# Other places for a batch's weighted sum over cached rows in a twelve-step attention loop

### What is the reference?

```python
def mla_attend(q, k, c_kv, mask, w_uv):
    s = jnp.einsum('bqhe,bkhe->bhqk', q, k).astype(jnp.float32) * ATTN_SCALE
    s = jnp.where(mask, s, -jnp.inf)
    p = jax.nn.softmax(s, axis=-1).astype(c_kv.dtype)
    o_lat = jnp.einsum('bhqk,bkc->bqhc', p, c_kv)
    return jnp.einsum('bqhc,chv->bqhv', o_lat, w_uv)

def mla_sample(...):
    def one(args):
        pt, q_seq, c_new, r_new = args
        lat = jnp.concatenate([cache_kv_latent[layer, pt].reshape(past, B_KV_LORA).astype(c_new.dtype), c_new], axis=0)
        kr = jnp.concatenate([cache_k_rope[layer, pt].reshape(past, B_ROPE).astype(r_new.dtype), r_new], axis=0)
        k = mla_keys(lat, kr, w_uk, g_kn, g_kr)
        return mla_attend(q_seq[None], k[None], lat[None], mask, w_uv)[0]
    o = lax.map(one, (page_table, q, c_kv_new, k_rope_new))
```

### What was edited?

In the list of SyncE the loads of later pages (`ahead`) stand in front of the first four value rows for pair 1, instead of behind them. On TensorE the first half of `values` goes from step 7 to step 8, behind the denominators, and the second half from step 10 to step 9. VectorE's scaling of the result goes from step 11 to step 10.

```diff
                     def batch(b, post, last):
                         for i in range(PR):
+                            if not last or i == 0:
+                                ahead(b, i + 3)
                             if post and i == 1:
                                 for j in range(4):
                                     value_rows(b - 1, j)
-                            if not last or i == 0:
-                                ahead(b, i + 3)
                             if post and i == 2:
                                 for j in range(4, NPG):
                                     value_rows(b - 1, j)
...
                             if post and G == 5:
                                 spread(b - 1)
-                            if post and G == 7:
-                                values(b - 1, 0, 4)
                             if post and G == 8:
                                 denominators(b - 1)
-                            if post and G == 10:
+                                values(b - 1, 0, 4)
+                            if post and G == 9:
                                 values(b - 1, 4, NJ)
                             if post and G == 11:
                                 turn_out(b - 1)
...
                             if post and G == 9:
                                 inverse(b - 1)
-                            if post and G == 11:
+                            if post and G == 10:
                                 out(b - 1)
```

### What did one profiled run look like?

How to read it: one execution, slowest core, us unless ns; L and a number is a source line. 1 busy time by engine, 2 the same in 40 slices (tenths; PEclk the granted TensorE clock), 3 DMA queues, 4 the chain that set the end, 5 groups by cost and what they waited for, 6 DMA issues and landing times. The chain is left out here.

```text
span 2854.0 us, 54132 instructions
## 1 busy us (share of the span) xinstructions
PE 2759.2 (97%) x19274; PEld 2617.2 (92%) x19274; DVE 1629.4 (57%) x2705; ACT 1299.1 (46%) x2332; POOL 403.7 (14%) x763
## 2 busy tenths in 40 slices
PE   8998699999999978999999999999999999999999
PEld 7865599998999968999999999999999999999999
DVE  5455766666666652555554444445677654676744
ACT  5536555655556542444453333334444433444433
POOL 0100533433334310000000000013000100000000
PEclk9999899999999989999999999999999999999999
DMA  6624112121222156565657555555555456555464
GB/s 197 230 68 108 31 33 61 48 61 51 60 63 51 52 197 187 152 186 180 188 163 211 163 162 165 167 172 175 163 163 169 146 162 185 163 166 164 144 182 128
DMA packets 696853, 393.54 MB, mean 138 GB/s; under 512 B 65240, under 2 KB 679330, under 8 KB 695720
## 3 DMA queue, kind: packets, MB, share of 16 engines
q1 hardware_dynamic: 684456, 378.64, 45.2%
q10 hardware_dynamic: 11824, 11.50, 1.2%
q0 software_dynamic: 368, 0.81, 0.1%
HBM read 368.13 MB, written 22.75 MB: 137 GB/s over the span
## 5 line engine op out<-in xcount | busy, mean ns | idle before, releaser
L288 DVE TENSOR_TENSOR w_lo_b<-stage,w_hi_b 128x2048 fp32r<-128x2048 f32 (+1 forms) x289 | 619.0, 2142 | 409.1 <-ACT w_hi_b L281 409.0
L281 ACT ACTIVATE w_hi_b<-stage 128x2048 fp32r<-128x2048 f32 (+1 forms) x289 | 518.0, 1792 | 587.2 <-PE bank L305 536.9
L300 PE MATMUL bank<-xnH,w_hi_b 128*128 128x288 f32 x2784 | 757.6, 299 | 19.4 <-DMA xnL<-xnL_scratch 11.8
L301 PE MATMUL bank<-xnL,w_hi_b 128*128 128x288 f32 x2784 | 752.0, 297 | 0.0
L300 PEld LDWEIGHTS bank<-xnH,w_hi_b 128*128 128x128 f32 x2784 | 525.3, 189 | 29.3 <-issue 28.6
L301 PEld LDWEIGHTS bank<-xnL,w_hi_b 128*128 128x128 f32 x2784 | 525.1, 189 | 0.3
L1649 PE MATMUL bank<-uk_all,lat 128*128 128x384 f32 (+1 forms) x1280 | 423.1, 331 | 30.9 <-ACT su L1854 15.7
L1651 PE MATMUL bank<-uk_all,lat 128*128 128x384 f32 (+1 forms) x1280 | 413.3, 323 | 0.0
L305 PE MATMUL bank<-xnH,w_lo_b 128*128 128x288 f32 x2784 | 396.5, 295 | 0.0
L305 PEld LDWEIGHTS bank<-xnH,w_lo_b 128*128 128x128 f32 x2784 | 378.1, 188 | 0.0
L1650 PE MATMUL bank<-uk_all,lat 128*128 128x384 f32 (+1 forms) x960 | 305.7, 318 | 0.0
(11 more groups left out here) (514 smaller groups left out, 3734.7 us busy)
## 6 DMA issues: line engine op xcount, KB each, us to landing
stage<-in_w_in_dram SPq DMA_DIRECT2D x88, 1024.0 KB, 5.2
stage<-in_w_up_dram SPq DMA_DIRECT2D x88, 1024.0 KB, 5.3
stage<-in_w_down_dram SPq DMA_DIRECT2D x64, 704.0 KB, 4.5
raw<-in_cache_kv_latent_dram SPq DMA_DIRECT2D x256, 64.0 KB, 1.8
stage<-in_w_branch_a_dram SPq DMA_DIRECT2D x16, 1024.0 KB, 5.5
stage<-in_w_branch_b_dram SPq DMA_DIRECT2D x16, 1024.0 KB, 5.4
stage<-in_w_out_dram SPq DMA_DIRECT2D x16, 1024.0 KB, 5.5
vals<-in_cache_kv_latent_dram SPq DMA_DIRECT2D x60, 256.0 KB, 2.9
```

The lines of the kernel that those rows point to most:

```text
L281: act.activation(h, a, ACT.Copy).then_inc(w_hi, 1)
L288: dve.tensor_tensor(lo, a, h.bitcast(F32), ALU.subtract).then_inc(w_lo, 1)
L300: pe.matmul(out, hi, xH(k), start=first and k == 0, stop=False)
L301: pe.matmul(out, hi, xL(k), start=False, stop=False)
```

### How long did it take before?

| | |
|---|---|
| median of 3 runs | 2859.22 us (2856.18 to 2859.57) |
| profiled execution: own time, span | 2856.18 us, 2854.0 us |
| busy in the span: TensorE matmul, weight load | 97%, 92% |
| VectorE, ScalarE, GpSimd | 57%, 46%, 14% |
| mean granted TensorE clock | 0.989 |
| TensorE busy from 560 to 652 us (one batch of the middle) | 91.38 of 92 us |

### Faster or slower?

The kernel now needs 1.4% more time.

| | before | after |
|---|---|---|
| median | 2858.39 us (4 runs, 2856.18 to 2859.57) | 2897.15 us (4 runs, 2896.62 to 2898.66) |
| span of the profiled execution | 2854.0 us | 2895.7 us |
| mean granted TensorE clock | 0.989 | 0.985 |

The change made the kernel slower, by a ratio of 1.0138 (95% interval 1.0119 to 1.0155), or 38.8 us between the medians.

A forecast was written before the change was run, and what follows sets the result against it. TensorE was taken to bound the stage, busy nearly all of a batch. Six batches at 6.8 us (5.8 for the place, 1 for the clock) gave 41 us, less about 1 us for scaling: 2899 us, range 2883 to 2914.

The forecast's parts named there:

- The mechanism: Second half in step 9: TensorE reaches value rows before their late-issued loads land, idles, then follows the loads one by one.
- The forecast wait: TensorE at the second half's new place in step 9: idle nearly 5 us until the value loads arrive.
- The cost per batch: Second half moved to step 9: 6.8 us lost in each of batches 1 to 6, 41 us in all.
- the place alone: Second half in step 9 instead of 10: values and the products between end at 677.3 instead of 671.5, 5.8 us later.
- The slowed clock: TensorE after its pause in step 9: clock about 0.63, up to 2.6 us lost, put at 1 us a batch.
- The first and the last batch: Batch loop: no loss there, as the first has no remainder and the last loads nothing ahead at pair 2.
- The first half in step 8: First half of the value matmuls in its new step: finds its rows landed; no cost given.
- The earlier scaling: VectorE's scaling of the result, one step earlier: saves about 1 us, since the turn hardly waited for it.
- The other end: Squares and loads run ahead, step 9 finds its rows: small value-row and scaled-result waits go, some 6 us, 2853; faster 0.04.

### Why was the prediction right, and where its terms were off?

**The main cause.** The change moved the second half of the sum over the cached rows from step 10 to step 9, and its four loads stayed where they were in SyncE's list: behind two rotary loads that wait for ScalarE's squares in step 9. TensorE reached the rows' place before their loads were issued, stood about 4 us in each of six batches, and then followed the loads one by one. That single move, made alone in the kernel before, took 2896.6 us against 2859.4; the changed kernel without it took 2860.4; and the changed kernel with these four loads issued ahead of the rotary ones took 2852.9.

**The mechanism and the forecast** (TensorE waits for loads that are issued late; about 40 us more, 2899) held: 2897.15 us. The forecast wait of nearly 5 us was 3.9 to 4.5 us ahead of the first page. In the batch it was worked out on, TensorE was to be done with the values 11.3 us after the two rotary loads' issue; measured were 11.32 us (686.82 against 675.50).

Here a wait of the issuing engine held back what stood behind it in its list. In the kernel after, the value loads' own buffers were free once the first half's matmuls had ended at 669.5; the loads went out at 677.86, 2.36 us behind the start of the rotary loads, as in the kernel before, and they went out in step 8 once the rotary loads no longer stood in front. The Trainium skill, "DMA: Bandwidth & Descriptors", section "Anatomy of one DMA — SWDGE (gpsimd) path", says of DMAs on GpSimd's path that DMA engines don't wait on semaphores and that any such wait happens on the issuing sequencer before dispatch. The traces agree with that for these loads, which SyncE issues.

**The cost per batch** was put at 6.8 us and measured at 6.58 on the mean. That they come so close is in part luck, as two of the terms were off and nearly cancelled:

- The batch that the sum was read from was not a typical one. There the second half took 4.55 us before, waits on its loads included; the mean of the six batches was 3.52. The rows of its last page landed 4.2 us after their load's issue, the longest of the 60 value loads, whose median is 2.9. In this batch the change cost 5.78 us (10.33 less 4.55), the slower clock included, just what the sum gave for the place alone (5.8); in the other five it cost 6.48 to 7.36 us.
- The slowed clock was put at 1 us a batch, from a restart elsewhere in which 7 us ran at a mean of 0.63. Here the clock did fall to 0.50, in the batch shown for 3 us, but in those 3 us TensorE was taking pages as they landed, 1.2 to 1.4 us apart. From the last page's weight load to the next product it took 2.33 us (684.49 to 686.82), where before, at full clock, the same work took 2.00 us (669.42 to 671.42): about 0.3 us, not 1. Over the six batches this stretch took 2.00 to 2.84 us, mean 2.26, so the mean loss is about 0.3 us too. The two weight loads of the kernel before:

```profile
669.42 0.19 PEld L1761 LDWEIGHTS bank<-vals,sc_s 128*64 128x64 f32 x2 [0.98 <-DMA vals<-in_cache_kv_latent_dram]
...
671.42 0.19 PEld L1649 LDWEIGHTS bank<-uk_all,lat 128*128 128x128 f32 x1 [0.81 <-issue]
```

The Trainium skill, "TensorE: Matmul & The Clock Gate", section "HAM oscillation — how this bites in real kernels", describes just this pattern, a DMA wait between bursts of matmuls after which TensorE runs at half rate, and the trace agrees (1.00 before the wait, 0.50 behind it). That section of the Trainium skill counts half of the throttled time as lost, which would be about 1.5 us in this batch as an estimate. The trace shows 0.3: the weight loads of the last three pages each waited for a landing, so the loads set the pace then and not the matmuls.

**The first and the last batch** were left out of the sum, since the one has no remainder and the other issues no loads ahead for the pair in question. With the second half moved alone the trace shows six waits in the loop, as counted.

**The first half in step 8** was expected to find its rows landed, and did: its matmuls take 1.94 us before and 1.92 us after, with no wait for a load. With the second half and the scaling put back, what is left of the change, the first half's place and the order of the loads, is worth nothing that can be measured (ratio 1.0005, 0.9996 to 1.0015).

**The earlier scaling** was put at 1 us saved, and no run shows it: with the second half moved alone, the scaling in its old place, the kernel took 2896.6 us, with all of the change 2897.2. The one wait of the turn for the scaled result that the trace of the kernel before shows between 395 and 1085 us, 1.11 us, stands at 1083.76, behind the loop, where the change doesn't reach. It is still 1.1 us in the kernel with the loads issued ahead of the rotary ones.

**The other end**, 2853 us if step 9 found its rows, came out in its total: once the loads were issued in time the kernel took 2852.9 us. Its parts did so only for the waits on value rows, which fell from 5.2 to 0.2 us; the wait for the scaled result stayed. What failed in that branch was its condition: squares and loads don't run ahead of TensorE. ScalarE comes to the squares of step 9 only behind its eviction of product `p6` of that step (the first line here, from the timeline of the kernel before), and the rotary loads go out at 659.33:

```profile
658.51 0.41 ACT L1854 ACTIVATE su<-bank 128x288 f32<-128x288 f32 x1
658.82 0.25 ACT L1897 ACTIVATE sqr_n<-rows_r 128x64 f32<-128x64 f32 x1
...
659.05 0.24 ACT L1897 ACTIVATE sqr_n<-rows_r 128x64 f32<-128x64 f32 x1
```

### What carries over to other kernels?

When a consumer is moved earlier, look up where the issue of its loads stands in the issuing engine's list, and what the loads in front of it wait for: in this kernel a load was as late as the wait ahead of it in SyncE's list, though it didn't need that wait itself. If the consumer then overtakes the issue, move the load with it; here the change lost 38.8 us with the loads left behind, and gained 6.5 us over the kernel before with the loads moved too. And read a term from all iterations of a loop before multiplying it: one batch showed 4.55 us where the mean was 3.52.

### What did the runs show that was not expected?

The 1.2 GHz level cost little where it fell on matmuls that waited for their data anyway: 3 us at 0.50 in the batch shown cost about 0.3 us. With the value loads issued in time the stretch from the product ahead of the second half to the one behind it takes 2.86 us on average against 3.52 before; times 6 that is 4.0 us of the 6.5 us by which that kernel beat the one before. What makes up the rest is not shown: the two profiled executions differ by only 3.0 us in their spans (2851.0 against 2854.0).
